# Where products of more than 512 tokens are divided into two matmuls: in the middle, or at token 256

**Profiler page.** How to read it: one execution, slowest core, us unless ns; L and a number is a source line. 1 busy time by engine, 2 the same in 40 slices (tenths; PEclk the granted TensorE clock), 3 DMA queues, 4 the chain that set the end, 5 groups by cost and what they waited for, 6 DMA issues and landing times.

```text
span 2953.7 us, 50428 instructions
## 1 busy us (share of the span) xinstructions
PE 2881.6 (98%) x19731; PEld 2526.3 (86%) x19731; DVE 1848.8 (63%) x2724; ACT 1131.3 (38%) x1953; POOL 486.1 (16%) x518
## 2 busy tenths in 40 slices
PE   8999899999999999999999999999999999999998
PEld 7997799999998888989897777888887777788886
DVE  7874777765655656857576665444579766654444
ACT  4245634322245665422244333222343554432223
POOL 4411214200012433410001001000034221100001
PEclk9999999999999999999999999999999999999999
DMA  4221023232232111323333322333333200133332
GB/s 135 91 93 51 23 65 88 91 93 88 91 105 74 46 50 58 94 91 93 93 106 107 99 88 83 96 100 93 100 93 93 71 10 2 44 93 100 95 98 85
DMA packets 71090, 241.21 MB, mean 82 GB/s; under 512 B 8337, under 2 KB 13457, under 8 KB 70929
## 3 DMA queue, kind: packets, MB, share of 16 engines
q1 hardware_dynamic: 69648, 234.75, 25.9%
q0 software_dynamic: 1280, 4.20, 0.5%
HBM read 231.51 MB, written 2.10 MB: 79 GB/s over the span
## 4 chain that ended last, share of the span: by engine, by line
PE 80%; DVE 12%; issue 5%; ACT 2%; DVEq 1%; DMA 0%; POOL 0%; SPq 0%; ACTq 0%
PE ps L280 44%; PE ps L309 22%; DVE conv_acc L356 4%; PE ps L1498 1%; DVE conv_in L343 1%; PE ps L1452 1%; DVE w_low L239 1%; PE ps L1484 1%; PE ps L1478 1%; DVE conv_acc L353 1%; PE ps L1878 1%; PE ps L1911 1%; ACT x_hi L370 1%; PE ps L2291 1%; ACT w_high L234 1%
## 5 line engine op out<-in xcount | busy, mean ns | idle before, releaser
L280 PE MATMUL ps<-x_hi,w_high 128*128 128x264 f32 (+2 forms) x2712 | 698.7, 316 | 18.7 <-DVE x_lo L375 13.7
L280 PE MATMUL ps<-x_hi,w_low 128*128 128x264 f32 (+2 forms) x2712 | 692.9, 314 | 0.0
L280 PE MATMUL ps<-x_lo,w_high 128*128 128x264 f32 (+2 forms) x2712 | 692.3, 313 | 0.0
L234 ACT ACTIVATE w_high<-w_raw 128x1024 fp32r<-128x1024 f32 x426 | 446.6, 1050 | 406.3 <-DMA w_raw<-in_slabs 406.0
L239 DVE TENSOR_TENSOR w_low<-w_raw,w_high 128x1024 fp32r<-128x1024 f32 x346 | 434.9, 1257 | 194.7 <-ACT w_high L234 194.6
L280 PEld LDWEIGHTS ps<-x_hi,w_high 128*128 128x128 f32 x2712 | 444.8, 189 | 58.1 <-issue 11.1
L280 PEld LDWEIGHTS ps<-x_hi,w_low 128*128 128x128 f32 x2712 | 444.6, 189 | 30.6
L280 PEld LDWEIGHTS ps<-x_lo,w_high 128*128 128x128 f32 x2712 | 444.5, 189 | 30.5 <-issue 1.0
L356 DVE SCALAR_TENSOR_TENSOR conv_acc<-conv_in,par,conv_acc 128x528 f32<-128x528 f32 (+1 forms) x320 | 368.3, 1151 | 46.7 <-DVE conv_acc L353 3.7
L459 POOL TENSOR_TENSOR sqa<-sqa,rvar 128x512 f32<-128x512 f32 (+2 forms) x31 | 42.2, 1360 | 1340.4 <-ACT rvar L451 1339.1
L391 DVE TENSOR_TENSOR h<-ps,h 128x512 f32<-128x512 f32 (+1 forms) x120 | 83.3, 694 | 283.0 <-PE ps L280 192.8
(11 more groups left out here) (470 smaller groups left out, 4472.1 us busy)
## 6 DMA issues: line engine op xcount, KB each, us to landing
w_raw<-in_slabs SPq DMA_DIRECT2D x426, 512.0 KB, 3.6
rel_bias<-in_rel POOLq DMA_DIRECT2D x16, 256.0 KB, 2.8
h<-in_x SPq DMA_DIRECT2D x4, 528.0 KB, 6.8
out_y<-h SPq DMA_DIRECT2D x8, 256.0 KB, 2.1
sb_q_swap<-mix_x SPq DMA_DIRECT2D x16, 100.0 KB, 2.2
rel_k_swap<-mix_x SPq DMA_DIRECT2D x16, 96.0 KB, 2.8
mix_b<-mix_x SPq DMA_DIRECT2D x16, 64.0 KB, 2.1
rel_q_swap<-mix_x SPq DMA_DIRECT2D x16, 64.0 KB, 2.4
```

The costliest lines, as they stand in the source:

```text
L234: act.activation(w_high[:, n % RING, :], w_raw[:, n % RING, :], ACT.Copy).then_inc(S("w_hi"), 1)
L280: mm = pe.matmul(ps[:, 2 * tslot + k, 0:n], w, a[:, kb, c:c + n], start=first, stop=fin)
```

**Old kernel.**

- time, median of 3: 2951.42 us
- profiled execution: its own time / span: 2955.43 us / 2953.7 us
- TensorE busy (matmul): 2881.6 us, 98%
- VectorE, ScalarE, GpSimd busy: 63%, 38%, 16%
- mean granted TensorE clock: 0.993 of full speed
- chain that ended last: L280 / L309 (TensorE): 44% / 22%
- the same chain: VectorE, all lines: 12%
- products with 264 + 264 columns: 3,528 pairs
- products with 258 + 258 columns: 1,248 pairs

**Task.**

```python
z, xbc, dt_raw = jnp.split(u @ w_in, ...)        # 528 tokens, 1024 -> 5152
...
return hg.astype(u.dtype) @ w_out                # 2048 -> 1024
...
h = _causal_dwconv(u @ w_up, conv_w, conv_b)     # 1024 -> 5632, then 3 taps along the tokens
g, val = jnp.split(h, 2, axis=-1)
return (jax.nn.silu(g) * val) @ w_down           # 2816 -> 1024
...
return jnp.square(jax.nn.relu(h @ w_up)) @ w_down  # second block, 512 tokens
```

**Patch.**

`pieces_of` replaces `halves`: the first 256 tokens go to columns 256 to 511 of the first bank, the others (272 of 528, 260 of 516) to the start of the next bank, so the tile is one contiguous run of T columns in PSUM. `ps_at` is that run, and every reader takes it without the two-level pattern that `cut` made. The products of 512 tokens are as before.

```diff
+CUT = 256
+        def ps_at(bank, T):
+            return ps[:, bank:bank + 2, :].rearrange("p a n -> p (a n)")[:, CUT:CUT + T] if T > SEQ else ps[:, bank, 0:SEQ]
         def ps_tile(slot, T):
-            return ps[:, 2 * slot:2 * slot + 2, 0:T // 2] if T > SEQ else ps[:, 2 * slot, 0:SEQ]
-        def halves(T):
-            return ((0, T // 2), (T // 2, T // 2)) if T > SEQ else ((0, SEQ),)
-        def cut(ap, T):
-            return ap.rearrange("p (a b) -> p a b", a=2) if T > SEQ else ap
+            return ps_at(2 * slot, T)
+        def pieces_of(bank, T):
+            if T == SEQ:
+                return ((ps[:, bank, :], 0, SEQ),)
+            return ((ps[:, bank, CUT:SEQ], 0, CUT), (ps[:, bank + 1, 0:T - CUT], CUT, T - CUT))
...
-                        for k, (c, n) in enumerate(halves(T)):
-                            mm = pe.matmul(ps[:, 2 * tslot + k, 0:n], w, a[:, kb, c:c + n], start=first, stop=fin)
+                        for acc, c, n in pieces_of(2 * tslot, T):
+                            mm = pe.matmul(acc, w, a[:, kb, c:c + n], start=first, stop=fin)
...
-                    for k, (c, n) in enumerate(halves(T)):
-                        mm = pe.matmul(ps[:, bank + k, 0:n], w, a[:, kb, c:c + n], start=first, stop=fin)
+                    for acc, c, n in pieces_of(bank, T):
+                        mm = pe.matmul(acc, w, a[:, kb, c:c + n], start=first, stop=fin)
...
-                op = dve.tensor_tensor(cut(dst, T), src, cut(rstd[:, 0:T], T), ALU.mult)
+                op = dve.tensor_tensor(dst, src, rstd[:, 0:T], ALU.mult)
...
-                dve.tensor_tensor(cut(hv(u, T), T), ps_tile((TILE0[name] + u) % 2, T), cut(hv(u, T), T),
+                dve.tensor_tensor(hv(u, T), ps_tile((TILE0[name] + u) % 2, T), hv(u, T),
                                   ALU.add).then_inc(S("tile_taken"), 1)
...
-            act.activation(cut(rvar[:, 0:T], T), ps_tile(2, T), ACT.Ln, scale=1.0 / D, bias=eps_col[:])\
+            act.activation(rvar[:, 0:T], ps_tile(2, T), ACT.Ln, scale=1.0 / D, bias=eps_col[:])\
```

More of the change, by code:

```diff
@@ L342, in take_scaled @@
             if scale is None:
-                op = dve.tensor_tensor(cut(dst, T), src, cut(rstd[:, 0:T], T), ALU.mult)
+                op = dve.tensor_tensor(dst, src, rstd[:, 0:T], ALU.mult)
             else:
-                op = dve.scalar_tensor_tensor(cut(dst, T), src, scale, cut(rstd[:, 0:T], T), ALU.mult, ALU.mult)
+                op = dve.scalar_tensor_tensor(dst, src, scale, rstd[:, 0:T], ALU.mult, ALU.mult)
             op.then_inc(S("tile_taken"), 1)
@@ L464, in stats_pe @@
             pe.wait_ge(S("sumsq"), 7 * (stat_no(n) + 1) - (n == 9))
-            for k, (c, m) in enumerate(halves(T)):
-                mm = pe.matmul(ps[:, 4 + k, 0:m], ones[:, 0:P], sqa[:, c:c + m], start=True, stop=n < 9)
+            for acc, c, m in pieces_of(4, T):
+                mm = pe.matmul(acc, ones[:, 0:P], sqa[:, c:c + m], start=True, stop=n < 9)
             if n == 9:
@@ L871, in group_sum @@
                 pe.wait_ge(S("ssd_gsq"), 7 * (g + 1))
-                for k, (c, m) in enumerate(halves(LA)):
-                    mm = pe.matmul(ps[:, b0 + k, 0:m], ones[:, 0:P], gsq[g % 2][:, c:c + m], start=True, stop=True)
+                for acc, c, m in pieces_of(b0, LA):
+                    mm = pe.matmul(acc, ones[:, 0:P], gsq[g % 2][:, c:c + m], start=True, stop=True)
                 mm.then_inc(S("ssd_gsum"), 1)
@@ L1003, in group_factor @@
                     act.wait_ge(S("hg_full"), 4 * g)
-                act.activation(cut(rstd[:], LA), ps[:, b0:b0 + 2, 0:264], ACT.Ln, scale=1.0 / 512, bias=eps_col[:])\
+                act.activation(rstd[:], ps_at(b0, LA), ACT.Ln, scale=1.0 / 512, bias=eps_col[:])\
                    .then_inc(S("ssd_gln"), 1)
@@ L1241, in add_out @@
                 b, u = out_at(w), w % KT
-                dve.tensor_tensor(cut(h[:, u, :], LA), ps[:, b:b + 2, 0:264], cut(h[:, u, :], LA),
-                                  ALU.add).then_inc(S("tile_taken"), 1)
+                dve.tensor_tensor(h[:, u, :], ps_at(b, LA), h[:, u, :], ALU.add).then_inc(S("tile_taken"), 1)
             lows_begin(dve, "z")
@@ L1629, in take_v @@
                 dve.wait_ge(S("slab_done"), SV + 2 * f + 1)
-                dve.tensor_tensor(cut(X[:, 15, :], LA), ps[:, bank:bank + 2, 0:264], cut(rstd[:], LA), ALU.mult)\
+                dve.tensor_tensor(X[:, 15, :], ps_at(bank, LA), rstd[:], ALU.mult)\
                    .then_inc(S("tile_taken"), 1)
@@ L1634, in take_q @@
                 dve.wait_ge(S("slab_done"), SV + 2 * f + 2)
-                dve.scalar_tensor_tensor(cut(X[:, 8 + f, :], LA), ps[:, bank:bank + 2, 0:264], 0.125, cut(rstd[:], LA),
-                                         ALU.mult, ALU.mult).then_inc(S("tile_taken"), 1)
+                dve.scalar_tensor_tensor(X[:, 8 + f, :], ps_at(bank, LA), 0.125, rstd[:], ALU.mult, ALU.mult).then_inc(S("tile_taken"), 1)
             def take_vt(f):
@@ L1686, in add_out @@
                     dve.wait_ge(S("sb_even"), 4 * r + u // 2 + 1)
-                dve.tensor_tensor(cut(hv(u, LT_IN), LT_IN), ps[:, bank:bank + 2, 0:LT_IN // 2], cut(hv(u, LT_IN), LT_IN),
-                                  ALU.add).then_inc(S("tile_taken"), 1)
+                dve.tensor_tensor(hv(u, LT_IN), ps_at(bank, LT_IN), hv(u, LT_IN), ALU.add).then_inc(S("tile_taken"), 1)
             slab_lo(dve, SV)
```

**Forecast.** TensorE, busy 98% of the span, was taken to bound the kernel. From 2951.4 us, 5 us came off for the 258 pairs and nothing for the 264 pairs or VectorE, giving 2946 us, range 2918 to 2963.

**Effect.** The kernel needs nearly the same time, 0.29% more.

| | before | after |
|---|---|---|
| time, median (8 runs each) | 2950.93 us (2948.91 to 2956.98) | 2960.73 us (2956.69 to 2967.15) |
| ratio | | 1.0029, 95% interval 1.0017 to 1.0041 |
| profiled execution: time / span | 2955.43 / 2953.7 us | 2956.69 / 2955.0 us |
| TensorE busy | 2881.6 us | 2885.8 us |
| chain: TensorE / VectorE / issue | 80 / 12 / 5% | 84 / 10 / 3% |

What follows compares the result with a forecast made beforehand.

Steps and rivals of the forecast that it cites:

- TensorE is the limit where the change acts: Whole kernel: TensorE busy 98% of the span, its two product lines holding 66% of the chain of waits.
- A pair of 256 + 272 costs 240.0 ns, the same as 264 + 264: 528-column products, 3,528 pairs: on the line through 264 and 512, 116.6 plus 123.4 ns, so no change.
- The pairs of 258 + 258 become cheaper as 256 + 260: 516-column products, 1,248 pairs: from 238.9 to 234.9 ns if odd length and start cost 258 its extra, giving 5 us.
- VectorE gains nothing from one unbroken run: VectorE reads of 528 elements: two banks take 703 ns, as long as SBUF alone, so nothing to save.
- The way to faster, cost in steps of 16 columns: All 4,776 pairs: 256 takes 16 steps, not 17, 7.1 ns each; about 27 us saved, 2924; faster by over 0.2%: 0.39.
- The way to slower, a floor of about 119.4 ns under every piece: 3,528 pairs: 256 saves nothing, 272 pays 3.4 ns; about 10 us added, 2961; slower: 0.24.
- A slow form of the product for pieces of 256: Products with pieces as short as 256: would cost far more than the floor; held for unlikely, no separate chance given.

**Why the prediction was wrong.**

**What the change did.** It was forecast to make the kernel 5 us faster and made it 9.8 us slower (ratio 1.0029, interval 1.0017 to 1.0041). The cause is the pair of 528 columns, which costs 244.0 ns as 256 + 272 and 240.0 as 264 + 264, 3,528 times. The shorter piece saves nothing (two pieces of 256 cost 240.0 ns, just as two of 264), while the longer one is charged for its 8 columns more (two pieces of 272 cost 250.7). Each of these matmuls has a weight load of its own (the profile counts 19,731 of each), here of 128 columns. When the weights of a product were cut to 64 columns, so that a load took 135 ns and not 189, 256 + 272 fell from 244.0 to 240.0 ns and met 264 + 264, which stayed at 240.0. That points to the load as what makes the 4 ns. It rests on one run of each kernel, and the edit also halved the rows that a product writes to PSUM, which wasn't tried apart. The place of the pieces in PSUM isn't the cause as far as equal pieces show it: moved together into one unbroken run, 264 + 264 kept its 240.0 ns.

The Trainium skill (TensorE: Matmul & The Clock Gate, "Back-to-back issue gap") says of a stream of loads and matmuls that the spacing of the matmuls is set by both. The trace agrees: the same 528 columns as 256 + 272 cost 244.0 ns with loads of 128 columns and 240.0 with loads of 64. By the Trainium skill (the same page, "LDWEIGHTS (loading the stationary operand)") a load takes its columns divided by 1.2 in ns, an estimate of 107 ns for 128. The trace agrees in the slope, 54 ns for 64 columns, and not in the level: the load of 128 columns is recorded with 189 ns, and such loads overlap, as the pieces follow each other at about 120 ns.

**Point by point.**

- TensorE is the limit where the change acts: right. In the profiled executions its share of the chain rose from 80 to 84%, and of the 14.1 us that the dearer pairs add, 13.9 arrived when only the products of 528 tokens were changed (2965.36 us against 2951.45, ratio 1.0044, interval 1.0027 to 1.0061).
- A pair of 256 + 272 costs 240.0 ns, the same as 264 + 264: wrong, and this is the step that failed. It put 256 at 116.6 and 272 at 123.4 ns on a straight line through 264 and 512. Measured in pairs of equal pieces, 256 costs 120.0 and 272 costs 125.3. The price is no straight line there: from 256 to 264 it is flat, from 264 to 272 it rises 5.3 ns for 8 columns, and from 272 to 512 (226.7) 0.42 ns a column. The hint was in the profile of before, where 258 columns took 119.5 ns and 264 took 120.0, 6 columns for 0.5 ns where the line has 2.6.
- The pairs of 258 + 258 become cheaper as 256 + 260: right in kind, too large in size. They fell from 238.9 to 236.6 ns and not to 234.9. With this part alone the kernel took 2948.23 us, ratio 0.9988 (0.9978 to 0.9998): 3.2 us gained where 5 were forecast. The reason given, the odd length and start of the 258 piece, is not shown.
- VectorE gains nothing from one unbroken run: right. Its reads of 528 elements took 703 ns before and after. With the contiguous run but the cut in the middle the kernel took 2952.94 us, ratio 1.0003 (0.9994 to 1.0013).
- The way to faster, cost in steps of 16 columns: refuted. Two pieces of 256 cost as much as two of 264; a step fewer would have given 7 ns each.
- The way to slower, a floor of about 119.4 ns under every piece, so that 256 saves nothing and 272 pays: this is what happened to the 528 columns, at 244.0 ns where it gives about 243.4. It isn't what happened to the 516 columns, where 256 + 260 at 118.3 ns a piece goes under that floor. That its 2961 us met the measured 2960.73 so closely is partly luck, as the pairs of 528 columns cost 14.1 us more and not 12, and the pairs of 516 gave 2.8 back. Slower had been given the least weight of the three outcomes, though the flat step from 258 to 264 spoke for a floor more than for a line with one odd point.
- A slow form of the product for pieces of 256: didn't occur; 256 costs no more than 264.

**What stays open.** Why the order counts: long piece first costs 246.7 and 240.0 ns a pair, short piece first 244.0 and 236.6. And why 516 columns as 256 + 260 cost 236.6 ns, less than the 240.0 of 512 columns as 256 + 256 in the same execution: neither a single floor nor a price for each length gives both. Whether the start token, the column in PSUM or the piece that follows a change of weights does this wasn't tried apart.

**What to carry to other kernels.**

Take the price of a piece from the length of an unbroken run divided by its count, at sizes on both sides of the new one, and don't carry a line between two far sizes (here 264 and 512) on to a size below them. A nearly flat step between two neighbouring sizes (258 and 264) says that the line doesn't hold there. When a product must be divided, measure the pair and not only its pieces: 528 columns were cheapest in equal pieces (264 + 264, 240.0 ns, against 244.0 and 246.7), 516 columns in unequal ones, short piece first (256 + 260, 236.6 ns, against 238.9 for 258 + 258 and 240.0 for 260 + 256). The two parts of one change can have opposite signs: here 13.9 us lost and 3.2 gained, and only the second was worth keeping.

**What was not expected of the hardware.**

- The order of two pieces changes their price: 256 then 272 costs 244.0 ns, 272 then 256 costs 246.7; 256 then 260 costs 236.6, 260 then 256 costs 240.0.
- Fewer columns can cost more: 256 + 256 took 240.0 ns a pair, 256 + 260 in the same execution 236.6.
- Loads of 64 columns in place of 128 made single matmuls of 512 columns dearer, 229.5 ns against 226.7, so a shorter load isn't always a cheaper stream.
- One stage with identical work, the gated delta rule, took 5.9 us more in the profiled execution of before than in that of after, at granted clocks of 0.92 and 0.95 against 0.96 and 0.98. This is over half of the effect of the change.
